# Modulation weights in four quarter-channel blocks, a rebuilt router path, and a third expert of fixed place

**Profile.** One profiled execution on the slowest core, in us unless ns is written; L12 is line 12 of the kernel. 1 busy time (PEld: TensorE's weight loads), 2 busy tenths in 40 slices (PEclk: granted clock), 3 DMA queues, 4 the chain that ended last, 5 costly groups with the idle time before them and its releaser, 6 DMA issues.

```text
span 1146.4 us, 24547 instructions
## 1 busy us (share of the span) xinstructions
PE 966.4 (84%) x10075; PEld 545.1 (48%) x10076; DVE 355.5 (31%) x803; ACT 244.3 (21%) x365; POOL 8.0 (1%) x28
## 2 busy tenths in 40 slices
PE   7999998998997976988889898898876876876775
PEld 6799997753443432444444444444332432332332
DVE  3688888661221211222122121221211211211112
ACT  3634433530111110111011111111100100110112
POOL 0010000000000000000000000000000000000000
PEclk9999999999999998999999999999898998999998
DMA  9999788999999999999999999999999999999996
GB/s 358 397 353 354 274 310 305 431 390 430 426 429 428 429 425 429 428 430 426 428 426 430 426 431 426 429 429 427 428 426 429 429 428 425 429 428 429 425 426 281
DMA packets 56013, 466.78 MB, mean 407 GB/s; under 512 B 5172, under 2 KB 6260, under 8 KB 27316
## 3 DMA queue, kind: packets, MB, share of 16 engines
q1 hardware_dynamic: 55728, 466.12, 98.1%
q10 hardware_dynamic: 260, 0.30, 0.1%
HBM read 465.35 MB, written 1.05 MB: 407 GB/s over the span
## 4 chain that ended last, share of the span: by engine, by line
PE 49%; DMA 37%; issue 5%; DVE 4%; SPq 3%; ACT 1%; PEld 0%; another core or an unknown queue 0%; PEldq 0%; POOL 0%; POOLq 0%; ACTq 0%; DVEq 0%
PE B L1439 26%; DMA trio<-in_w_down_dram 18%; DMA W<-in_w_down_dram 14%; PE B L1126 9%; DMA W<-in_w_gate_up_dram 4%; PE B L1461 3%; PE B L1450 3%; SPq L439 2%; PE B L1385 2%; DMA raw<-in_w_ada_dram 2%; PE B L1202 1%; PE B L1391 1%; SPq L443 1%; DVE spare L827 1%; DVE spare L826 1%
## 5 line engine op out<-in xcount | busy, mean ns | idle before, releaser
L1439 PE MATMUL B<-W,trio 128*32 128x512 f32 (+1 forms) x4784 | 459.3, 527 | 60.4 <-DMA W<-in_w_gate_up_dram 43.6
L1439 PEld LDWEIGHTS B<-W,trio 128*32 128x32 f32 x4784 | 182.7, 112 | 291.7 <-issue 153.5
L694 ACT ACTIVATE EW<-EW 128x256 f32<-128x256 f32 x46 | 19.2, 416 | 677.9 <-DVE EW L1058 677.9
L1058 DVE TENSOR_SCALAR EW<-B 128x256 f32<-128x256 f32 x46 | 19.5, 424 | 448.7 <-PE B L1439 448.7
L1450 PE MATMUL B<-b_gu,trio 128*32 128x256 f32 x736 | 56.4, 416 | 66.7 <-issue 55.2
L1126 PE MATMUL B<-hh,wh 128*128 128x256 f32 x384 | 109.5, 285 | 0.0
L1126 PE MATMUL B<-hl,wh 128*128 128x256 f32 x384 | 108.9, 284 | 0.0
L1126 PE MATMUL B<-hh,wl 128*128 128x256 f32 x384 | 108.9, 284 | 0.0
L1126 PEld LDWEIGHTS B<-hh,wh 128*128 128x128 f32 x384 | 74.1, 193 | 2.5 <-issue 2.5
L1461 PE MATMUL B<-EW,trio 32*128 32x256 f32 x752 | 67.2, 426 | 8.7 <-PE B L1461 7.8
L587 ACT ACTIVATE wh<-raw 128x2048 fp32r<-128x2048 f32 (+1 forms) x32 | 54.1, 1703 | 94.6 <-PE B L1126 76.9
(11 more groups left out here) (250 smaller groups left out, 705.0 us busy)
## 6 DMA issues: line engine op xcount, KB each, us to landing
W<-in_w_gate_up_dram SPq DMA_DIRECT2D x112, 2048.0 KB, 32.4
W<-in_w_down_dram SPq DMA_DIRECT2D x48, 2048.0 KB, 37.4
spare<-in_w_gate_up_dram SPq DMA_DIRECT2D x16, 2048.0 KB, 36.2
trio<-in_w_down_dram SPq DMA_DIRECT2D x15, 2048.0 KB, 40.5
raw<-in_w_in_dram SPq DMA_DIRECT2D x10, 2048.0 KB, 13.4
raw<-in_w_ada_dram SPq DMA_DIRECT2D x8, 2048.0 KB, 9.5
raw<-in_w_in_dram SPq DMA_DIRECT2D x4, 1024.0 KB, 15.8
W<-in_w_ada_dram SPq DMA_DIRECT2D x2, 2048.0 KB, 21.6
```

The lines of the kernel that those rows point to most:

```text
L694: A(sg, gs, ACT.Sigmoid, scale=ALPHA).then_inc(sig_ready, 1)
L1058: V.tensor_scalar(halves(gs), paired(GU[:, 0:QC]), LIMIT, None, ALU.min).then_inc(gmin_ready, 1)
L1439: t = M(o, src[:, k % KQ, CAP * (k // KQ):CAP * (k // KQ) + CAP], w, start=(first and k == 0), stop=(k == KT - 1))
```

**Starting point.**

| | before |
|---|---|
| device time, median of three | 1151.72 us |
| device time of the profiled execution | 1148.13 us |
| its span | 1146.4 us |
| PE busy | 966.4 us (84%) |
| VectorE busy | 355.5 us (31%) |
| ScalarE busy | 244.3 us (21%) |
| moved | 466.78 MB, mean 407 GB/s |
| chain that ended last | PE 49%, DMA 37%, issue 5%, DVE 4%, SPq 3% |

**Reference program.**

```python
mod = silu(c) @ w_ada + b_ada            # (1, 6 * 1024): shift, scale, gate, twice
sh_m, sc_m, g_m, sh_f, sc_f, g_f = split(mod, 6)
h = rms_norm(x) * (1 + sc_m) + sh_m      # x: 256 tokens x 1024
z = h @ w_in                             # seven sections of 1024 columns; v is the first one used
m = ...                                  # short convolution, chunked spatial gate, sigmoid gates
x = x + g_m * (m @ w_out)
h = rms_norm(x) * (1 + sc_f) + sh_f
logits = h @ router_w + router_b         # 32 experts
top_logit, top_e = top_k(logits, 4); top_w = softmax(top_logit)
# each token goes to its 4 experts:
gu = h @ w_gate_up[e] + b_gate_up[e]; gate, up = min(gu[:1024], 7), clip(gu[1024:], -7, 7)
y = (gate * sigmoid(1.702 * gate) * (up + 1)) @ w_down[e] + b_down[e]
out = rms_norm(x + g_f * sum(top_w * y))
```

**Patch.** The shift and scale columns of `w_ada` are loaded as four blocks of 256 channels, each with its shift and its scale columns in two transfers, so that a row of a transfer is 256 elements long where it was 512; the transfers of the V weights are placed between them. Per block PE, VectorE and ScalarE make shift and scale and modulate two blocks of 128 channels. The weighings (1, 3), (2, 0), (2, 1) and (2, 2) of the later thirds come one bank of products earlier, the first sum one earlier and the second one later.

From the last output product on: the router's second half is multiplied straight into the logits' banks, token half by token half; the top four are found by `match_replace` and a comparison in place of `max_index` and one-hots; the softmax runs over all 32 values and is masked; weights, biases and the down bias sum are moved behind the first gathered tokens. Expert 2 too has a fixed place, and its load waits only for `first_ready`, not for the order. The bias of the gate and up product is added after the first unit's products instead of ahead of them. Helpers and bank assignments follow.

```diff
+    GROUPS = 4
+    GW = D // GROUPS
...
-        (("ada", 0, 0), R0), (("ada", 0, 1), R1), (("in", V_, 0), R2), (("ada", 0, 2), ASIDE_SPARE), (("ada", 0, 3), ASIDE_M), (("in", V_, 1), R3),
+        (("ada", 0, 0), R0), (("in", V_, 0), R2), (("ada", 0, 1), R1), (("ada", 0, 2), ASIDE_SPARE), (("in", V_, 1), R3), (("ada", 0, 3), ASIDE_M),
...
-    WEIGH_AT = {1: (1, 0), 4: (1, 1), 7: (1, 2), 10: (1, 3), 13: (2, 0), 16: (2, 1), 18: (2, 2), 20: (2, 3)}
-    SUM_AT = {12: 1, 22: 2}
+    WEIGH_AT = {1: (1, 0), 4: (1, 1), 7: (1, 2), 9: (1, 3), 12: (2, 0), 15: (2, 1), 17: (2, 2), 20: (2, 3)}
+    SUM_AT = {11: 1, 23: 2}
...
-        FIXED = 2
+        FIXED = 3
...
-                    side, kind_of = h // 2, h % 2
-                    c0 = D * kind_of + HALF * side
-                    src = w_ada[0].rearrange("(k p) n -> p k n", p=P)[:, :, c0:c0 + HALF]
-                    dst = raw_slot(n).rearrange("p (k n) -> p k n", k=KT)
+                    src = w_ada[0].rearrange("(k p) (i n) -> p k i n", p=P, n=D)[:, :, 0:2, GW * h:GW * h + GW]
...
-                elif n == unit_no[("ada", 0, 1)]:
-                    sp.dma_start(dst[:, 0:4, :], src[:, 0:4, :]).then_inc(s_ada_top, 16)
-                    sp.dma_start(dst[:, 4:8, :], src[:, 4:8, :]).then_inc(landed(n)[0], 16)
+                    rest = (dst[:, 2:4, :], src[:, 2:4, :], landed(n)[0])
+                elif kind == "ada" and s == 0:
+                    for i in range(2):
+                        sp.dma_start(dst[:, :, i, :], src[:, :, i, :]).then_inc(s_group[h], 16)
+                    if h % 2 == 1:
+                        to, of, of_rest = rest
+                        sp.dma_start(to, of).then_inc(of_rest, 16)
...
-            sp.wait_ge(x_added, 1)
+            sp.wait_ge(spread_out, NQ)
...
+            sp.wait_ge(first_ready, 1)
+            before = sp.value_load(freed_first, min_val=0, max_val=UNITS * ALL_ROUNDS)
+            for j in range(UNITS):
+                sp.wait_ge(released, before + (j + 1))
+                load(j, FIXED - 1)
             sp.wait_ge(order_ready, 2)
             with sp.Fori(0, TURNS - 1) as i:
-                for r in range(TURN):
-                    next_expert(TURN * i + r, UNITS * r)
-            next_expert(E - 2 - TURN, 0)
+                for q in range(1, TURN + 1):
+                    next_expert(TURN * i + q, UNITS * (q % TURN))
...
-            for side in range(PARTS):
-                k0 = side * KT // PARTS
-                piece_high(k0)
-                tokens_high(k0)
-                tokens_high(k0 + 1)
-                piece_high(k0 + 1)
-                tokens_high(k0 + 2)
-                tokens_high(k0 + 3)
-                piece_high(k0 + 2)
-                piece_high(k0 + 3)
+            for g in range(GROUPS):
+                piece_high(2 * g)
+                tokens_high(2 * g)
+                tokens_high(2 * g + 1)
+                piece_high(2 * g + 1)
...
+            act.wait_ge(part_done, 1)
+            A(part, B[6][:, 0:T + P], ACT.Copy).then_inc(part_ready, 1)
             act.wait_ge(x2_var, 1)
-            A(stat[:, STD2:STD2 + TA], stat[:, VAR2:VAR2 + TA], ACT.Sqrt).then_inc(x2_std, 1)
-            act.wait_ge(h2T_done, 4)
-            A(hT[:, QW:KT, P:T], B[3][:, :].rearrange("p (k t) -> p k t", t=P), ACT.Copy).then_inc(h2T_act, 1)
-            act.wait_ge(part_done, 1)
-            A(part, B[6][:, 0:T], ACT.Copy).then_inc(part_ready, 1)
-            act.wait_ge(top_ready, 1)
+            act.wait_ge(c_eps, 1)
...
+            for g in range(GROUPS):
+                k0 = 2 * g
+                ks = slice(k0, k0 + 2)
+                dve.wait_ge(ada_used, g + 1)
+                if g > 0:
+                    dve.wait_ge(modT_done, g)
+                V.tensor_copy(mod[:, 0, :], first_bank(g)[:, :]).then_inc(part_row, 1)
+                if g == GROUPS - 1:
                     V.memset(cond[:, 0, :], 1.0).then_inc(ones_ready, 1)
-                dve.wait_ge(modT_done, 2 * side + 2)
-                step(V.tensor_tensor(shm[:, ks], first_bank(side, 0)[:, 0:QW], cols[:, 5 * KT + k0:5 * KT + k0 + QW], ALU.add))
-                step(V.tensor_tensor(scm[:, ks], first_bank(side, 1)[:, 0:QW], cols[:, ks], ALU.mult))
...
+            def choose(a):
+
+                dve.wait_ge(lg_done, a + 1)
+                if a == 0:
+                    step(V.tensor_tensor(shl, lg_shift, rb, ALU.add))
+                step(V.scalar_tensor_tensor(logits[:, a, 0:E], lg[a], stat[:, RST2 + a:RST2 + a + 1], shl, ALU.mult, ALU.add))
+                V.max(top[:, a, :], logits[:, a, 0:E]).then_inc(top_ready, 1)
+                dve.wait_ge(top_ready, a + 1)
+                step(V.memset(top[:, a, TOP_K:8], ABSENT))
+                step(V.match_replace(zap[:, a, :], top[:, a, :], logits[:, a, :], TAKEN))
+                V.tensor_tensor(mask[:, a, :], zap[:, a, 0:E], logits[:, a, 0:E], ALU.not_equal).then_inc(mask_ready, 1)
+
+            def keep_chosen(a):
+
+                dve.wait_ge(exp_done, a + 1)
+                dve.wait_ge(mask_ready, a + 1)
+                step(V.scalar_tensor_tensor(chosen[:, a, :], expd[:, a, :], 1.0, mask[:, a, :], ALU.mult, ALU.mult, accum_out=esum[:, a:a + 1]))
+
             h_norm(0, 0)
+            dve.wait_ge(absent_set, 1)
+            choose(0)
+            choose(1)
             h_norm(0, 1)
             h_norm(1, 0)
...
-            V.tensor_copy(wts4.rearrange("p a (r e) -> p a r e", e=E), wts[:, :, :].unsqueeze(2).broadcast_to([P, TA, P // E, E])).then_inc(wts_ready, 1)
-
+                keep_chosen(a)
+            V.reciprocal(esum, esum).then_inc(wts_ready, 1)
+            dve.wait_ge(wts_ready, 1)
             step(V.scalar_tensor_tensor(over, ranks[:, TA * E:TA * E + E].unsqueeze(2).broadcast_to([P, E, MAXR - 1]), 1.0 / CAP,
                                         iota[:, 1:MAXR].unsqueeze(1).broadcast_to([P, E, MAXR - 1]), ALU.mult, ALU.is_gt))
             step(V.tensor_reduce(nover, over, AX.X, ALU.add))
             V.tensor_scalar(n_rounds[:, 0:FIXED], nover[0:1, 0:FIXED], 1.0, None, ALU.add).then_inc(table_ready, 1)
+            V.tensor_scalar(freed_first, nover[0:1, 0:1], float(UNITS), None, ALU.mult).then_inc(first_ready, 1)
+            dve.wait_ge(hTg_done, 1)
+            V.tensor_copy(hTg, G[:, 0:QC].rearrange("p (q s) -> p q s", q=KQ)).then_inc(hTg_ready, 1)
+            select_bias(0)
+            V.tensor_tensor(wts[:, :, :], chosen, esum.unsqueeze(2).broadcast_to([P, TA, E]), ALU.mult).then_inc(wts_ready, 1)
+            dve.wait_ge(wts_ready, 2)
             select_weighted(0)
-            select_bias(0)
...
+            def modulation(g):
+
+                if g == 0:
                     pe.wait_ge(cond_ready, 1)
-                if part > 0:
-                    pe.wait_ge(hT_dve, 2 * g + 2)
-                n = unit_no[("ada", 0, 2 * part + g)]
-                if part == 0 and g == 1:
-                    pe.wait_ge(s_ada_top, 16)
                 else:
-                    arrived(n)
-                w = raw_slot(n).rearrange("p (k n) -> p k n", k=KT)
+                    pe.wait_ge(hT_dve, 2 * g)
+                pe.wait_ge(s_group[g], 32)
+                w = raw_slot(unit_no[("ada", 0, g)]).rearrange("p (k n) -> p k n", k=KT)
                 for k in range(KT):
                     j = k % 4
-                    if part == 0 and g == 1 and k == 4:
-                        arrived(n)
-                    t = M(first_bank(part, g)[32 * j:32 * j + 32, :], cond[:, k, :], w[:, k, :], start=(k < 4), stop=(k >= 4))
+                    t = M(first_bank(g)[32 * j:32 * j + 32, :], cond[:, k, :], w[:, k, :], start=(k < 4), stop=(k >= 4))
                 t.then_inc(ada_used, 1)
...
+            modulation(0)
+            turn_tokens(0)
+            turn_sums(0)
+            turn_tokens(1).then_inc(xnT_done, 1)
...
-            v_high(0)
-            v_high(1)
-            v_low(0)
-            v_high(2)
-            modulation(1, 0)
-            v_high(3)
-            turn_sums(1, 0)
-            modulation(1, 1)
-            v_low(1, (0,))
-            turn_sums(1, 1)
-            v_low(1, (1,))
-            v_high(4)
-            v_high(5)
-            v_low(2)
-            v_high(6)
-            v_high(7)
-            v_low(3)
+            for g in range(GROUPS):
+                v_high(2 * g)
+                v_high(2 * g + 1)
+                if g < GROUPS - 1:
+                    modulation(g + 1)
+                v_low(g)
+                if g < GROUPS - 1:
+                    turn_sums(g + 1)
...
+            def route_early():
+
+                for k in range(4):
+                    M(B[6][32 * k:32 * k + 32, 0:T], rw[:, k, :], hT[:, k, :], start=True, stop=True)
+                for k in range(KT):
+                    j = k % 4
+                    t = M(B[6][32 * j:32 * j + 32, T:T + P], rw[:, k, :], shm[:, k:k + 1].broadcast_to([P, P]), start=(k < 4), stop=(k >= 4))
+                t.then_inc(part_done, 1)
+
...
```

(194 more changed lines are left out.)

117 lines of the change are left out of this document (53 added, 64 removed).

**Effect.** The edit cost 1.2% of the run time.

The kernel became slower: 1165.06 us, the median of four runs (1163.84 to 1166.75), against 1151.81 us for the kernel before in the same comparison (four runs, 1149.38 to 1151.96). The ratio is 1.0121, 95% interval 1.0102 to 1.0140. The span of the profiled execution grew from 1146.4 to 1162.7 us, by 16.3 us. PE, VectorE and ScalarE are busy for nearly the same time as before (963.5, 353.8 and 247.8 us), so nothing of that is work; it is waiting.

What follows compares the result with a forecast made beforehand. From about 200 us the transfer of expert weights at 428 GB/s bounds the kernel, so stream start and holes set the end. Gains 5.6 + 1.5 + 2.1 = 9.2 us: 1151.7 to 1142.5 us, range 1136 to 1148.5.

Steps and rivals of the forecast that it cites:

- the weighings one bank earlier: Hole around 190 us, PE waiting for the weighed last third, 2.8 us of lost transfer: weighings one bank earlier win 1.5 us.
- The V stage: V products ahead of the expert stream: only two blocks' products remain after the last modulation, weights landing as before; 5.6 us won.
- The hole at 248 us: At 248 to 252 us the issuing queue waits for the experts' order; fixing expert 2 removes this, 2.1 us won.
- once the ring is full: Router path after the first releases: the rest of its gain buys nothing once the ring is full.
- The way to the other side: Slower short-row modulation loads eat the V gain; expert 2's second round opens some 4 us; about 1156 us, slower given 0.05.

**Why the prediction was wrong.**

The forecast was 1142.5 us, 9 us faster; the kernel took 1165.1 us, 13 us slower. The basis of it held: the kernel is bound by the stream of expert weights at 428 GB/s, and its end moves with the stream's start and holes (14.9 of the 16.3 us by which the profiled span grew are transfer lost or won in two places). Two of three steps on top of it failed.

**The main cause: the weighings one bank earlier.** The step counted their earlier place (a bank is 48 products on PE, the unit in which VectorE's work is placed) as 1.5 us won from a hole around 190 us, where PE waits for the weighed last third of the modulation. It lost 9 to 13 us instead: the two tables of banks alone, in the old kernel, cost 8.6 us (1158.8 against 1149.4 us), and the changed kernel took 1.0005 times the time before with the old tables put back and 1.0121 times with the new ones, 13.3 us more. VectorE takes its work in program order: it sat idle for 11.0 us before a weighing whose load had not landed, and the split written behind that weighing followed only after it. Moved ahead by one bank, the weighing of the second block of the last third stands in front of the split of an input weight that frees the slot of the first `w_out` load; that load stands ahead of the next modulation load in the one issuing queue. So both go out together, and the modulation load lands after 14.0 us instead of 8.9. Then the next weighing, early in program order again, makes VectorE wait those 11.0 us for it with the next split behind it, and the round repeats: 21.6 us from one modulation load to the next where it was 13.7. I had looked at which bank a weighing was written in, and not at what stood behind it on VectorE and ahead of it in the queue. What shows the mechanism is the changed kernel with only the order of four loads changed, the modulation loads ahead of the `w_out` loads: 1149.6 us, ratio 1.0001, 13.8 us won, with the new banks still in it and PE busy without a hole from 160 to 220 us.

The modulation load landed 4.9 us behind the `w_out` load that was issued 0.4 us ahead of it (14.0 and 9.5 us after issue), and its 14.0 us are 5.1 more than it took alone; 2 MB need 4.9 us at 428 GB/s (2,097 KB / 428). The Trainium skill, DMA: Bandwidth & Descriptors, section Queues, rings and completion order, says under HWDGE ordering that each SDMA engine consumes descriptors in ring order; the two landing times agree with it.

**The V stage.** The step said that only two blocks' products would remain after the last modulation, and that the weights would arrive as before: 5.6 us won. Measured, the stage ends 5.2 us later (56.16 against 50.95 us), and the four blocks cost 5.1 us at the end of the kernel. What remains after the last modulation is as short as forecast, 5.7 us (50.42 to 56.16), but it begins at 50.4 us and not at about 39.8, where the last modulation of the kernel before was done. The step left out what the PE does before that. PE waited for a modulation load once, 2.7 us, ahead of the stage (2.9 us before), and never within it: the stage is a serial chain on PE and not a race against the loads, and the change made that chain longer. This is PE in the changed kernel around the second block, and at the start of the third (start, duration, line; idle time in brackets):

```profile
22.91 1.92 PE L1162 MATMUL B<-raw,tmp 128*32 128x512 f32 x16
...
26.71 0.95 PE L1170 MATMUL B<-stat,mod 128*128 128x1 f32 x8
28.96 1.20 PE L1210 MATMUL B<-wh,hh 128*128 128x512 f32 x4 [1.30 <-ACT hh L607]
...
38.89 2.07 PE L1210 MATMUL B<-wh,hh 128*128 128x512 f32 x4 [1.30 <-ACT hh L607]
40.76 1.81 PE L1210 MATMUL B<-wl,hh 128*128 128x512 f32 x4
```

The x16 row is a modulation product, the x8 row its sums. Before, two of the four modulation products and their sums were done ahead of the V stage. Now only one is, and three lie in it: one more product and sum, 1.9 + 0.8 us. Each sum is followed by VectorE's and ScalarE's steps with no PE work left to put over them: three times 1.3 us idle, where the old stage had one wait within it, 0.3 us ahead of its second half. And of the third block, right after such an idle, eight products took 2.07 and 1.81 us for four where others take 1.20 and 1.08, with a granted clock of 0.83 of 2.4 GHz over 35 to 45 us, so part of that at 1.2 GHz, against 1.00 before: 1.6 us. These add up to 2.7 + 3.6 + 1.6 = 7.9 of the 8.3 us by which the stage grew (28.6 to 36.9 us), of which 3.1 us came back through its earlier start.

**The hole at 248 us.** This step, the wait for the experts' order that is gone, held: forecast 2.1 us, measured 2.2 us in the kernel with the rebuilt path and the third fixed expert alone, which took 1145.9 against 1149.4 us, 4.5 us less by its ratio. The issuing queue waits 0.8 us for the order instead of 7.1. Whether the third fixed expert or the shorter path closed the hole was not separated. The 2.4 us by which the changed kernel gains in the same place do not bear on the step, as its stream is late there: the kernel before with only the new banks had that hole closed too, 424 GB/s from 240 to 260 us. The new path is also some 3.3 us shorter from the end of the last output product to the first gate and up product or its bias (240.3 to 252.9 us against 228.3 to 244.3). As forecast, the rate shows nothing of that once the ring is full: 428 GB/s from 300 to 700 us in both.

**The way to the other side** that I named, 1156 us by slow short rows and a third expert that needs a second round, was not it. The loads of the V stage did move more slowly, 368 against 392 GB/s from 20 to 35 us, but up to 160 us both kernels had moved the same to 0.3% (337 and 338 GB/s); and the third fixed expert opened no hole: 428 GB/s from 260 to 280 us in the kernel with the rebuilt path alone.

**What stays open.** The parts do not quite add up: 8.6 (banks), 5.1 (four blocks) and -4.5 (path) make 9.2 us, and the change costs 13.9 us by its ratio. About 2.4 us of the difference can be laid to the hole at 248 us, which a late stream closes by itself, so that it is counted twice. The other 2 us lie within the error of the ratios, about 2 us for each of them, and have no cause shown. Of the 4.5 us of the path, 2.2 are accounted for.

**What to carry to other kernels.**

Before work is moved earlier on an in-order engine, list what stands behind it: if that work waits for a transfer, everything behind it waits too, and here a split 2.3 us long held back the loads that fed the whole next stage. In a queue shared by several consumers, put the transfer first that is on the chain, and compare its time to landing before and after: 14 us instead of 9 for the same 2 MB was 5.1 of the 7.9 us by which the loop grew, in one row. When a stage is cut into more blocks, count the serial steps of each block on PE and look for the work that covers the other engines' part; here the finer cut put three products and three idles of 1.3 us where there had been two products and one idle of 0.3.

**What the runs showed that I had not expected.**

The order of four 2 MB loads in the queue is worth 13.8 us of 1165 us here (ratio 1.0001 with the other order and 1.0121 with this one, nothing else changed), with the same bytes and the same work on every engine. And PE's clock came down to its lower level, 1.2 of 2.4 GHz, once in the V stage of each of the three profiled kernels with the four blocks, each time right after one of the 1.3 us idles: at 38.89 us in the changed kernel (granted clock 0.83 from 35 to 45 us), at 37.33 us with the loads reordered (0.83 there too), and already at 28.93 us with the old banks (0.83 from 25 to 35 us, 1.00 from 35 to 45). Four products then took up to 2.07 us instead of 1.2 or less, for some 3.5 to 4.5 us; after the other idles of the same length the clock held.
